# Context norm scaled one weight piece ahead, table loads spread, attention begun by halves

## The diff under test

1. Scaling and taking low parts are two methods now. In the grouped projection DVE scales the chunks that ACT will round at w already at w - 1, and takes their low parts at w before it scales the next ones. `CONTEXT_AT` deals the eight chunks two by two to w = 5 to 8 (before: one, two, two, two, one at 5 to 9).
2. ACT runs a dummy `Ln` at w = 5 (it brings the table in). The `Ln` of the keys' norm moves from w = 7 to w = 9 and its `Exp` to w = 10.
3. The rotations are at later pieces: `swapped` of group 2 at w = 8, 3 at 9, 0, 1, 4 and 5 at 10, with the sums of the rows (L2959) between 1 and 4; `kept` and `turn` move accordingly.
4. In both attentions the first step takes its maxima in two halves and each exponential waits for its own half; in every step a turn waits only for the exponentials that it reads.

```diff
--- before.py
+++ after.py
@@ -486,24 +486,32 @@
 
                 for c in range(a, b + 1):
                     if c < b:
-                        for s in self.passes[turn]:
-                            t = self.segment(s)
-                            ins = dve.scalar_tensor_tensor(out=self.x[:, c, t], in0=self.src[:, c, t], scalar=self.gain(c, s), in1=self.rstd[:, t],
-                                                           op0=ALU.mult, op1=ALU.mult)
-                        ins.then_inc(self.scaled.h, 1)
+                        self.scale_chunk(dve, c, turn)
                     if self.parts and c > a:
                         if before:
                             before(c - 1)
-                        dve.wait_ge(self.rounded.h, self.rounded.at(turn * C + c))
-                        for s in self.passes[turn]:
-                            t = self.segment(s)
-                            low, high = self.parts[1][:, c - 1, t], self.parts[0][:, c - 1, t].bitcast(F32)
-                            if self.shift is None:
-                                ins = dve.tensor_tensor(low, self.x[:, c - 1, t], high, ALU.subtract)
-                            else:
-                                ins = dve.scalar_tensor_tensor(out=low, in0=self.x[:, c - 1, t], scalar=self.shift(c - 1, s), in1=high,
-                                                               op0=ALU.add, op1=ALU.subtract)
-                        ins.then_inc(self.parted.h, 1)
+                        self.low_chunk(dve, c - 1, turn)
+
+            def scale_chunk(self, dve, c, turn):
+
+                for s in self.passes[turn]:
+                    t = self.segment(s)
+                    ins = dve.scalar_tensor_tensor(out=self.x[:, c, t], in0=self.src[:, c, t], scalar=self.gain(c, s), in1=self.rstd[:, t],
+                                                   op0=ALU.mult, op1=ALU.mult)
+                ins.then_inc(self.scaled.h, 1)
+
+            def low_chunk(self, dve, c, turn):
+
+                dve.wait_ge(self.rounded.h, self.rounded.at(turn * C + c + 1))
+                for s in self.passes[turn]:
+                    t = self.segment(s)
+                    low, high = self.parts[1][:, c, t], self.parts[0][:, c, t].bitcast(F32)
+                    if self.shift is None:
+                        ins = dve.tensor_tensor(low, self.x[:, c, t], high, ALU.subtract)
+                    else:
+                        ins = dve.scalar_tensor_tensor(out=low, in0=self.x[:, c, t], scalar=self.shift(c, s), in1=high,
+                                                       op0=ALU.add, op1=ALU.subtract)
+                ins.then_inc(self.parted.h, 1)
 
             def act(self, act, before):
                 if self.lead:
@@ -2386,8 +2394,8 @@
                             mm.then_inc(scores_done.h, 1)
                         if 0 <= i - 2 < N:
                             u = i - 2
-                            pe.wait_ge(exp_done.h, exp_done.at(2 * u + 2))
                             for t in range(turns(u)):
+                                pe.wait_ge(exp_done.h, exp_done.at(2 * u + (4 * t + 3) // (nk(u) // P) + 1))
                                 free_bank(("turn", u, t))
                                 for n in range(4):
                                     half, j = divmod(4 * t + n, nk(u) // P)
@@ -2461,12 +2469,13 @@
                                 dve.tensor_tensor(scores(i)[:, :, 0:T], scores(i)[:, :, 0:T], bias, ALU.add).then_inc(biased.h, 1)
                                 n_bias += 1
                                 dve.wait_ge(biased.h, biased.at(n_bias))
-                            taken = dve.tensor_reduce(nm[:, i % 3, :], scores(i), AX.X, ALU.max, negate=True)
-                            if scale_of:
-                                taken.then_inc(biased.h, 1)
-                                dve.wait_ge(biased.h, biased.at(i + 1))
-                                taken = dve.tensor_tensor(nm[:, i % 3, :], nm[:, i % 3, :], scale_of(i), ALU.mult)
-                            taken.then_inc(max_done.h, 1)
+                            for a, b in (((0, 1), (1, 2)) if i == 0 else ((0, 2),)):
+                                taken = dve.tensor_reduce(nm[:, i % 3, a:b], scores(i)[:, a:b, :], AX.X, ALU.max, negate=True)
+                                if scale_of:
+                                    taken.then_inc(biased.h, 1)
+                                    dve.wait_ge(biased.h, biased.at(i + 1 + (b == 2)))
+                                    taken = dve.tensor_tensor(nm[:, i % 3, a:b], nm[:, i % 3, a:b], scale_of(i)[:, a:b], ALU.mult)
+                                taken.then_inc(max_done.h, 1)
 
                 @block.scalar
                 def _(act):
@@ -2485,21 +2494,24 @@
                                     act.activation(pT[:, u % 2, 512 * t:512 * t + 512], ps[:, turn_bank(("turn", u, t)), :], ACT.Copy).then_inc(turned_out.h, 1)
                         if i < N:
                             b, s = divmod(i, PER)
-                            act.wait_ge(max_done.h, max_done.at(i + 1))
+                            if i:
+                                act.wait_ge(max_done.h, max_done.at(i + 2))
                             if i >= 3:
                                 act.wait_ge(turned.h, turned.at(turned_upto(i - 3, turns(i - 3) - 1)))
                             if s == 0 and b >= 3:
                                 act.wait_ge(inverse_done.h, inverse_done.at(b - 2))
                             for half in range(2):
+                                if i == 0:
+                                    act.wait_ge(max_done.h, max_done.at(half + 1))
                                 act.activation(pr[:, i % 3, half * 512:half * 512 + nk(i)], scores(i)[:, half, :], ACT.Exp, bias=nm[:, i % 3, half:half + 1],
                                                scale=scale_of(i)[:, half:half + 1] if scale_of else 1.0,
                                                accum_out=sums[:, b % 3, 2 * s + half:2 * s + half + 1]).then_inc(exp_done.h, 1)
             n_turns = sum(turns(u) for u in range(N))
             n_dve = sum(on_dve(u, t) for u in range(N) for t in range(turns(u)))
-            for s, n in ((scores_done, N), (max_done, N), (exp_done, 2 * N), (turned, n_turns), (turned_out, n_turns - n_dve), (dve_turned_out, n_dve), (attended, N),
+            for s, n in ((scores_done, N), (max_done, N + 1), (exp_done, 2 * N), (turned, n_turns), (turned_out, n_turns - n_dve), (dve_turned_out, n_dve), (attended, N),
                          (norm_turned, BLOCKS), (spread_done, BLOCKS), (inverse_done, BLOCKS), (normed, BLOCKS - 1), (output_hi, BLOCKS - 1), (attended_out, BLOCKS - 1)):
                 s.advance(n)
-            biased.advance(N if scale_of else sum(s[2] is not None for s in steps))
+            biased.advance(N + 1 if scale_of else sum(s[2] is not None for s in steps))
             return LastBlock(steps[N - PER][4], 6 + (BLOCKS - 1) % 2, whole[:, (BLOCKS - 1) % 2, :], spread)
 
         def add_gated(i, n, at, w):
@@ -2938,7 +2950,7 @@
             def table(j, n):
                 return rope[:, j:j + 1, :].broadcast_to([P, groups[n][1].shape[1], T])
 
-            CONTEXT_AT = {5: (0,), 6: (1, 2), 7: (3, 4), 8: (5, 6), 9: (7,)}
+            CONTEXT_AT = {5: (0, 1), 6: (2, 3), 7: (4, 5), 8: (6, 7)}
 
             class Rope:
 
@@ -2949,16 +2961,19 @@
                         for n in range(2):
                             pe.wait_ge(gq_squared, n + 1)
                             pe.matmul(ps[:, n, :], k("ones64"), sq[:, n, :], start=True, stop=True).then_inc(gq_sum, 1)
-                    for n in {6: (2,), 8: (3,), 9: (0, 1), 10: (4, 5)}.get(w, ()):
+                    for n in {8: (2,), 9: (3,), 10: (0, 1)}.get(w, ()):
                         self.swapped(pe, n)
                     if w == 10:
                         pe.wait_ge(gq_log, 1)
+                        pe.wait_ge(act_evacuated.h, act_evacuated.at(6))
                         for b in range(TB):
                             for c in range(C):
                                 at = 2 * (C * b + c)
                                 mm = pe.matmul(ps[:, 0, at:at + 2], sq[:, 2 + c // 2, c % 2 * T + b * P:c % 2 * T + b * P + P],
                                                k("ones64", 0, P).rearrange("p (h n) -> p h n", h=2)[:, :, 0], start=True, stop=True)
                         mm.then_inc(rows_summed.h, 1)
+                        self.swapped(pe, 4)
+                        self.swapped(pe, 5)
 
                 def swapped(self, pe, n):
                     m = ORDER.index(n)
@@ -2975,10 +2990,13 @@
                 def act(self, act, w):
                     if w in CONTEXT_AT:
                         mix1_norm.round(act, CONTEXT_AT[w][0], CONTEXT_AT[w][-1] + 1, turn=1)
-                    if w == 7:
+                    if w == 5:
+                        act.activation(idle[:, :], eps[:, :], ACT.Ln)
+                    if w == 9:
```

(28 more changed lines are left out.)

## What the kernel has to compute

```python
def qknorm_gqa_mixer(h_lat, h_ctx, w_qkv, q_gain, k_gain, w_o, ang_row, ang_col, with_ctx_out):
    q, k, v = project_qkv(h_lat, w_qkv, GQA_HEADS, GQA_KV_HEADS)
    qc, kc, vc = project_qkv(h_ctx, w_qkv, GQA_HEADS, GQA_KV_HEADS)
    q = axial_rope(rms_norm(q, q_gain), ang_row, ang_col)
    k = axial_rope(rms_norm(k, k_gain), ang_row, ang_col)
    kc = rms_norm(kc, k_gain)
    k_all = jnp.concatenate([kc, k], axis=1)
    v_all = jnp.concatenate([vc, v], axis=1)
    ...
        s = jnp.einsum('bqhgd,bshd->bhgqs', q_b, k_all).astype(jnp.float32) * scale
        p = jax.nn.softmax(s, axis=-1).astype(v.dtype)
        return jnp.einsum('bhgqs,bshd->bqhgd', p, v_all)
```

## The kernel as it stood

| what | value |
|---|---|
| median of 3 runs | 2109.38 us (2108.65 to 2114.85) |
| the profiled execution's own time | 2108.42 us |
| its span | 2106.6 us |
| PE busy | 2030.0 us, 96% of the span |
| DVE busy | 1426.5 us, 68% |
| ACT busy | 1060.6 us, 50% |
| grouped projection, w = 4 to 11 | 1772.65 to about 1820.6 us |
| first scores of the grouped attention | 1821.87 us |
| maxima over 128x1024 scores (L2464), one | about 1.23 us |
| exponential of 128x512 scores (L2494), one | about 0.77 us |

### Its profile

How to read it: one execution, slowest core, us unless ns; L and a number is a source line. 1 busy time by engine, 2 the same in 40 slices (tenths; PEclk the granted TensorE clock), 3 DMA queues, 4 the chain that set the end, 5 groups by cost and what they waited for, 6 DMA issues and landing times. The chain is left out here.

```text
span 2106.6 us, 36682 instructions
## 1 busy us (share of the span) xinstructions
PE 2030.0 (96%) x15086; PEld 1838.0 (87%) x15086; DVE 1426.5 (68%) x2182; ACT 1060.6 (50%) x1978; POOL 35.8 (2%) x34
## 2 busy tenths in 40 slices
PE   8978999999999999999989999999999998899998
PEld 7858998899999999999987877878888887778998
DVE  7676588887888668878676347476774227667554
ACT  5665444467777554444465237453222217556444
POOL 0000000000000000000010000000000001000000
PEclk9988999999999999999999999999999999999999
DMA  6503577754444567767543221235563322114553
GB/s 221 201 1 120 171 258 263 257 192 143 147 142 141 182 227 256 255 246 247 196 158 107 98 71 36 91 120 170 182 197 101 100 93 94 41 61 160 190 185 127
DMA packets 95414, 329.19 MB, mean 156 GB/s; under 512 B 10384, under 2 KB 15888, under 8 KB 95248
## 3 DMA queue, kind: packets, MB, share of 16 engines
q1 hardware_dynamic: 95248, 326.85, 46.5%
HBM read 325.76 MB, written 1.05 MB: 155 GB/s over the span
## 5 line engine op out<-in xcount | busy, mean ns | idle before, releaser
L336 DVE TENSOR_TENSOR wlo<-raw,whi 128x1024 fp32r<-128x1024 f32 (+1 forms) x502 | 613.9, 1225 | 397.9 <-ACT whi L330 394.6
L330 ACT ACTIVATE whi<-raw 128x1024 fp32r<-128x1024 f32 (+1 forms) x502 | 526.3, 1051 | 414.3 <-PE ps L703 378.3
L701 PE MATMUL ps<-x_hi,whi 128*128 128x512 f32 (+1 forms) x976 | 335.1, 343 | 14.8 <-DVE x_lo L504 6.7
L702 PE MATMUL ps<-x_lo,whi 128*128 128x512 f32 (+1 forms) x976 | 331.0, 339 | 0.0
L703 PE MATMUL ps<-x_hi,wlo 128*128 128x512 f32 (+1 forms) x976 | 330.4, 338 | 0.0
L701 PE MATMUL ps<-xT_hi,whi 128*128 128x256 f32 x1136 | 325.2, 286 | 3.2 <-DVE xT_lo L502 2.9
L702 PE MATMUL ps<-xT_lo,whi 128*128 128x256 f32 x1136 | 317.8, 280 | 0.0
L703 PE MATMUL ps<-xT_hi,wlo 128*128 128x256 f32 x1136 | 317.4, 279 | 0.0
L701 PE MATMUL ps<-gh,whi 128*128 128x256 f32 x1024 | 286.4, 280 | 0.5 <-issue 0.5
L702 PE MATMUL ps<-gl,whi 128*128 128x256 f32 x1024 | 285.8, 279 | 0.0
L703 PE MATMUL ps<-gh,wlo 128*128 128x256 f32 x1024 | 285.8, 279 | 0.0
(11 more groups left out here) (426 smaller groups left out, 3367.6 us busy)
## 6 DMA issues: line engine op xcount, KB each, us to landing
raw<-peer_u_t SPq DMA_DIRECT2D x128, 512.0 KB, 3.8
raw<-peer_v_t SPq DMA_DIRECT2D x128, 512.0 KB, 4.1
raw<-ffn_in_t SPq DMA_DIRECT2D x88, 512.0 KB, 4.1
raw<-ffn_out_t SPq DMA_DIRECT2D x44, 512.0 KB, 3.7
raw<-qkv_t SPq DMA_DIRECT2D x36, 512.0 KB, 3.7
raw<-ada_t SPq DMA_DIRECT2D x32, 512.0 KB, 5.5
gated<-ada_t SPq DMA_DIRECT2D x32, 512.0 KB, 5.6
x<-ada_t SPq DMA_DIRECT2D x32, 512.0 KB, 4.3
```

What stands on the lines that cost most here:

```text
L330: act.activation(whi[:, n % SPLIT, 0:w], raw[:, g % RAW, 0:w], ACT.Copy).then_inc(hi_done, 1)
L336: dve.tensor_tensor(wlo[:, n % SPLIT, 0:w], raw[:, g % RAW, 0:w], whi[:, n % SPLIT, 0:w].bitcast(F32), ALU.subtract).then_inc(lo_done, 1)
L701: pe.matmul(place, wh, xh, start=start, stop=False, skip_group_check=shared)
L702: pe.matmul(place, wh, xl, start=False, stop=False, skip_group_check=shared)
```

## Timing with the edit

Change in run time: -0.46%.

Beside the kernel before on the same chip, the changed kernel took 2100.32 us (median of 6 runs, 2098.75 to 2104.07) against 2110.48 us. The ratio is 0.9954, with a 95% interval of 0.9943 to 0.9965, so the change makes the kernel faster. The ratios are not exactly the quotients of the medians (0.9952 in the first comparison). One of the 31 runs of the kernel before that four of the experiments share took 3343.16 us at a granted clock of 0.556, and the ratios leave it out. The profiled execution of the first comparison took 2104.07 us, the slowest of its six; its span is 2102.3 us, against 2106.6 us before.

A forecast was written before the change was run, and what follows sets the result against it. PE was taken to bound the kernel, stopping only where it has no work in hand. Projection 5.2 us plus attentions 1.2 us made about 6.4 us, counted as 6.1, giving 2103.3 us, range 2100 to 2107.5.

The forecast's parts named there:

- The stop and its clock: Grouped projection, piece w = 8: the 5.38 us stop and an estimated 2 us of low clock go, about 7.4 us.
- The new stop ahead of piece 6: Grouped projection: a table load ahead of ACT's rounding delays DVE's low part, opening a stop of about 2.2 us.
- later pieces stay ahead of TensorE: Grouped projection, behind piece 6: later pieces are ready before PE needs them; the projection nets about 5.2 us.
- The attentions: Start of both attentions: halved first maxima let the exponential start about 0.6 us sooner in each; later steps gain little.
- the sum: Whole kernel: projection 5.2 plus attentions 1.2 gives about 6.4 us of gain, of which 6.1 is counted.
- The other side: Grouped projection: DVE falls behind at pieces 6 to 8, stops drop the clock, w = 10 waits add; about 2112 us.

The follow-up runs named there:

- the second comparison: The whole change timed once more, unaltered, beside the kernel before: 2101.73 us against 2109.29 us, ratio 0.9968 (0.9956 to 0.9980).

## Review

### Why the prediction was right, and where it missed

The prediction was 2103.3 us with a range of 2100 to 2107.5; the kernel took 2100.32 us, beside a time before of 2110.48 us in that comparison. The direction and the mechanism held, and the gain was larger than foretold: 10 and 7.6 us by the medians of two comparisons, against 6.1. The time lies only 0.3 us above the lower end of the range, and about 3 us of the first comparison's gain come from nothing that the prediction named.

**The main cause.** ScalarE rounds each piece of weights (128x1024) to its high part, VectorE subtracts to get its low part, and TensorE's matmuls on the piece wait for that. Before the change ScalarE ran the keys' Ln and Exp with two table loads of 1.28 us between two pieces, and the next piece's split came 5 us late: TensorE stood still for 5.38 us ahead of piece 8 of the grouped projection. With the loads moved to other pieces that stop is gone, and the stretch from the block's first matmul to the first scores of the attention went from 49.22 us to 45.13 and, in a second trace, 43.49 us. With the Ln and Exp and their two loads alone put back where they were, a stop of 3.36 us returned, the clock fell behind it, and the stretch took 49.04 us. Near the end of the stretch the clock was low in every trace, and cost 3.4 us in some and 1.7 us in others, so traces with the same loss there are to be compared. With 3.4 us lost, putting the loads back made the stretch 3.9 us longer (49.04 against 45.13 us); with 1.7 us lost, the whole change had made it 5.73 us shorter (49.22 to 43.49 us). The second part of the gain is the scaling one piece ahead, told below. The change also moves the rotations of queries and keys to later pieces; no run moves them alone, so what they are worth by themselves is open.

**The stop and its clock.** The prediction said that 5.38 us of stop and about 2 us of low clock on the piece behind it would go, 7.4 us together. Both went. That piece had taken 5.04 us, from 1792.52 us to the rotation behind it (timeline of the kernel before):

```profile
1797.56 1.02 PE L2973 MATMUL ps<-gqa_q,swap_q 128*128 128x512 f32 x2
```

After the change the same piece took 2.9 us, so the clock's part was 2.1 us; the estimate was good. The mean granted clock of 0.66 from 1790 to 1800 us also covers idle time, and only what falls on busy matmuls counts. On the engine's two levels the Trainium skill (TensorE: Matmul & The Clock Gate, section "What's actually happening") says that the granted clock is either 1.2 or 2.4 GHz; the one-microsecond windows here agree, with values of 0.50 and 1.00 and others only where the clock turned.

**The new stop ahead of piece 6.** It was foretold at about 2.2 us, from the one load that the change puts at w = 5, where piece 6 is split. A stop came, of 1.28 us, and the way to it had been misread: the prediction put the load ahead of ScalarE's rounding of the two chunks of the context, so that VectorE would wait for it and do four operations behind it. In the code the load comes behind the rounding. VectorE does those operations while the table loads and then waits 1.18 us for the split of the piece. A further stop of 0.30 us ahead of piece 5 had not been seen: VectorE scales two chunks before it takes that piece's low part. The sum of the two is 1.58 us against 2.2, and so the projection's idle time shrank by 3.8 us where 3.2 was foretold.

**Scaling ahead.** In the changed kernel VectorE scales the context's chunks one piece earlier than ScalarE rounds them. The prediction gave this part no gain and saw in it only work for VectorE and a risk. With the chunks dealt and scaled as before, and all else as changed, TensorE stopped 1.8 us more in all, and at the same mean clock (0.96) the stretch was 45.87 us and not 43.49. So this part of the change holds 2.4 us of the gain. What the prediction had wrong is the reason why later pieces stay ahead of TensorE: they did, but not from the moved tables alone. If the scaling is not done ahead, ScalarE waits 1.69 us for it at three of the pieces and 0.7 us at a fourth. A stop taken away shows the next wait behind it, and this one was within the time that the first had hidden.

**The attentions.** Foretold were 0.6 us for each of the two, from maxima taken in halves. The wait for the first exponentials fell by 0.5 us in both (2.3 to 1.8 and 2.8 to 2.3 us), but from their first scores to the next product the two traces of the whole change gained 0.2 us in the grouped one and 0.45 and 0.75 us in the other. The changed attention alone, in the kernel before, gave a ratio of 1.0003 (0.9993 to 1.0012), nothing that a timing can show. The term was too large by 0.2 to 0.5 us.

**What the sum missed.** The second trace gives 5.73 us in the stretch and 0.96 us in the two attentions, 6.7 us in all; the second comparison's ratio gives 6.8 us. The first trace gives 4.1 + 0.45 + 0.2 = 4.8 us, since near the end of the stretch the low clock cost it 3.4 us and not 1.7. The first comparison's 9.7 us by its ratio is more than either. Two things outside of the changed parts differ between executions by as much. The part of the execution ahead of the block, nearly untouched, ends between 1769.97 and 1775.57 us in eight traces. And in the norm behind the attention TensorE stops for 2.93 us in all eight; the clock was halved behind this stop in six of them, which cost 1.7 us, and stayed at 1.00 in the two traces of the whole change. Whether the change has a part in that or it was chance, two traces can't tell. That the excess is such scatter was argued and not shown.

**The other side.** The feared case was that VectorE, with chunks packed closer, would fall behind at pieces 6 to 8 and each stop would drop the clock. VectorE's low part was late at piece 6, but the clock stayed at 1.00 from 1773.77 to 1806 us, and the low part of piece 8 was ready about 0.5 us before TensorE came to it (1788.70 us against 1789.17).

### What to carry to other kernels

A table load that nothing urgent stands behind costs TensorE nothing; what it costs is what stands behind it in the queue of its engine. When ScalarE also prepares the operands of the matmuls, place each function switch behind the preparation that is needed next; here two between two pieces cost far more than one. Before pricing such a move, read from the code what stands on either side of it in each engine's order, and ask which wait comes next once the longest is gone: here a handshake of up to 1.69 us a piece between ScalarE and VectorE was worth 2.4 us more. When a gain is below half a per cent, read the length of the touched stretch in more than one trace, beside its mean clock, because the whole time scatters by as much as the gain, and compare only stretches in which the clock was low for as long.

### What the runs showed of the hardware

- The granted clock fell with TensorE busy. The 32 matmuls of two columns took 3.63 us where the clock stayed full; in all eight traces the clock was halved 2.4 to 4.9 us after their beginning, without idle time ahead. In two traces of the same instructions the low clock then cost 1.7 us once and 3.4 us once. The two traces that lost 3.4 us here are the two in which the clock fell earliest, 2.4 and 2.9 us after the beginning; in the other six it fell after 3.2 to 4.9 us and cost 1.7 us.
- The same stop did not always cost clock. Stops of 1.28 to 1.45 us left the clock at 1.00. A stop of 2.3 us for the first exponentials of the grouped attention left it at 1.00 in the kernel before and was followed by half clock, 1.7 us lost, with the new projection alone. A stop of 2.93 us in the norm behind the attention, the same in eight traces, was followed by half clock in six of them. In the stop of 5.38 us the clock fell 3.3 us after its beginning, and behind the stop of 3.36 us it fell 1.0 us after TensorE went on.
- Ln and then Exp took two table loads, 1.28 us each, in every trace. The Trainium skill (ScalarE: Activation LUTs, section "Table sets: the hidden batching unit") says that ln followed by exp needs one load, since one set holds both. In this program it was not so, and the measurement decides.
- A switch cost little more than its load: the load at 1785.24 us of the kernel before began 0.01 us after the activation ahead of it had ended, and the next activation began 0.02 us after the load. The Trainium skill (ScalarE: Activation LUTs, section "What ACT_TABLE_LOAD costs") gives about 1283 ns for the load, which the trace's 1.28 us bears out, and another 1380 ns of drain, for which there is no room between these rows.
